# The routing stage between output projection and experts: reordered operations, and two token gathers issued first

### What is the reference?

```python
h = h + merged @ w_out
p_group = jax.nn.softmax(xf @ w_rg + b_rg, axis=-1)          # xf = rms_norm(h, norm_ffn)
g_sel = jnp.argmax(p_group, axis=-1)
p_g = jnp.max(p_group, axis=-1, keepdims=True)
e_logits = (xf @ w_re + b_re).reshape(-1, N_GROUPS, EXPERTS_PER_GROUP)
e_logits = jnp.einsum('tge,tg->te', e_logits, jax.nn.one_hot(g_sel, N_GROUPS))
top_p, top_i = lax.top_k(jax.nn.softmax(e_logits, axis=-1), TOP_K)
w = p_g * top_p / jnp.sum(top_p, axis=-1, keepdims=True)
gates = jnp.einsum('tk,tke->te', w, jax.nn.one_hot(g_sel[:, None] * 4 + top_i, N_EXPERTS))
act = silu(einsum('td,edf->tef', x, w_eg)) * einsum('td,edf->tef', x, w_eu) * gates[..., None]
y = jnp.einsum('tef,efd->td', act, w_ed)
```

### What was edited?

- Mixing: the last tile is done in halves. TensorE ends columns 0 to 511 first, and VectorE adds the residual to them; the transposes and logits of tile 7 and the first four transposes of tile 8 stand between the parts of the second half's matmuls.
- Routing: the operations for the gates (softmax sums, reciprocals, products) stand behind the table. The nine adds for the running sum over tiles are one scan over (expert, tile) that restarts at each expert by a multiplier of 0. The two mask products and their sums are one operation each over both choices; the block's start is folded into another operation. The comparisons for the table read bfloat16 operands (float32 before); those for the block parts are one operation for both choices. The multiplication by the tile number moves from GpSimd to VectorE, that by the lane is one ScalarE operation.
- The owners of blocks 0 and 1 are made alone, ahead of the table (semaphore `two_owned`), and SyncE loads the first weights on them. The other owners and the number of block pairs are made behind the table.
- GpSimd gathers the rows of blocks 0 and 1 right behind each other; block 1 goes to `xg_second`, which lies in the room of the down weights of odd blocks.
- ScalarE splits the gate's weights ahead of the exponentials.

```diff
+                def mix(n, half, ks=range(KD)):
+                    pe.wait_ge(m_lowered, 2 * n + 2)
...
+                    for k in ks:
...
+                    return mm
+
+                def turn_last(half):
+                    n = NT - 1
+                    pe.wait_ge(half_ready, half + 1)
+                    wait(pe, h_copied, 2 * (n - 1) + half + 1)
+                    for j in range(4 * half, 4 * half + 4):
+                        mm = pe.transpose(tx[:, half, P * (j % 4):P * (j % 4) + P], h[:, n, P * j:P * j + P], c["ident"][:, :])
+                    mm.then_inc(h_turned, 1)
...
+                    pe.wait_ge(h_copied, 2 * n + (1 if n == NT - 1 else 2))
...
+                        if n == NT - 1 and k == KD // 2:
+                            pe.wait_ge(h_copied, 2 * n + 2)
...
+                for n in range(NT - 1):
+                    mix(n, 0)
+                    mix(n, 1).then_inc(mixed, 1)
...
+                n = NT - 1
+                mix(n, 0).then_inc(half_mixed, 1)
+                turn_rows(n - 1)
+                mix(n, 1, range(0, KD // 2))
+                route(n - 1)
+                turn_last(0)
+                mix(n, 1, range(KD // 2, KD)).then_inc(mixed, 1)
+                turn_last(1)
+                route(n)
...
+                    if n == NT - 1:
+                        dve.wait_ge(half_mixed, 1)
+                        dve.tensor_tensor(h[:, n, 0:512], om[:, 0, :], xr[:, n % 2, 0:512], ALU.add).then_inc(half_ready, 1)
+                        take_logits(n - 1)
+                        copy_last(0)
+                        dve.wait_ge(mixed, n + 1)
+                        dve.tensor_tensor(h[:, n, 512:D], om[:, 1, :], xr[:, n % 2, 512:D], ALU.add).then_inc(half_ready, 1)
+                        copy_last(1)
+                        return
...
+                fresh = counts["fresh"][:, :].rearrange("p (e n) -> p e n", n=NT)
+                pool.memset(fresh[:, :, 0:1], 0.0)
+                pool.memset(fresh[:, :, 1:NT], 1.0)
+                for n in ("block", "row"):
+                    pool.tensor_copy(counts[n + "_b"][:, :], counts_i[n][:, :])
...
+        M12 = spare(NT * NE, 2 * NT * NE).rearrange("p (k n e) -> p k n e", k=2, n=NT)
+        M_flat, S_flat = spare(NT * NE * 3, NT * NE), spare(NT * NE * 6, NT * NE)
+        M, S = (x.rearrange("p (e n) -> p n e", n=NT) for x in (M_flat, S_flat))
+        nb = sb("nb", [P, NE])
+        before = sb("before", [P, NE + 1])
...
+        part_b, row_b = (sb(n, [P, 2, NT], BF16) for n in ("part_b", "row_b"))
...
+        xg, xg_second = (cols(lo * D, 2 * D)[0:ROWS, :].rearrange("p (t n) -> p t n", t=2) for lo in (12, 10))
...
+        def over_blocks(e, step, begun=False):
+
+            if begun:
+                step(0, 0, 0, None)
             e.wait_ge(owned, 1)
             pairs = e.value_load(owner[0:1, SLOTBLOCKS:SLOTBLOCKS + 1], min_val=0, max_val=PAIRS - LEAST_PAIRS) + LEAST_PAIRS
-            step(0, 0, 0, None)
+            if not begun:
+                step(0, 0, 0, None)
...
+                sp.wait_ge(two_owned, 1)
+                over_blocks(sp, step, begun=True)
...
             def _(pool):
-                for k in two:
-                    pool.wait_ge(at_part_made, k + 1)
-                    pool.tensor_tensor(token[:, k, :, 0, :], at_part[:, k, :, :],
-                                       tiles[:, :].unsqueeze(2).to_broadcast([P, NT, SB2]), ALU.mult).then_inc(tiles_made, 1)
-
                 def gather(b, u):
-                    wait(pool, turned, TG * b, pool_turns)
+                    second = isinstance(b, int) and b == 1
+                    if not second:
+                        wait(pool, turned, TG * b, pool_turns)
                     pool.tensor_copy(index[:, u, :], table[:, ds(2 * b, 2)]).then_inc(indexed, 1)
                     wait(pool, indexed, b + 1, pool_turns)
                     for t in two:
-                        pool.indirect_dma_start(out=xg[:, t, :], out_offset=None, in_=dram["x_rows"],
+                        pool.indirect_dma_start(out=(xg_second if second else xg)[:, t, :], out_offset=None, in_=dram["x_rows"],
                                                 in_offset=bass.IndirectOffsetOnAxis(ap=index[:, u, t:t + 1], axis=0))\
-                            .then_inc(x_loaded, 16)
+                            .then_inc(x_second_loaded if second else x_loaded, 16)
...
+                    if last != "end" and behind(b):
...
                 gather(0, 0)
+                gather(1, 1)
...
+                    second = isinstance(b, int) and b == 1
+                    src = xg_second if second else xg
+                    if 0 in groups and second:
+                        pe.wait_ge(x_second_loaded, 32)
+                    elif 0 in groups:
+                        pe.wait_ge(x_loaded, 32 * b if behind(b) else 32)
...
+                ranks = rank[:, 0:NT * NE].rearrange("p (n e) -> p n e", e=NE)
+                pe.matmul(cp[:, 0:NE], c["ones"][:, :], S[:, NT - 1, :], start=True, stop=True)
+                pe.matmul(ranks, c["keep_stick"][:, :], M[:, :, :], start=True, stop=False, skip_group_check=True)
+                pe.matmul(ranks[:, 1:NT, :], c["ones"][:, :], S[:, 0:NT - 1, :], start=False, stop=True, skip_group_check=True)\
+                  .then_inc(counted, 1)
+                pe.wait_ge(lanes_made, 1)
...
+                act.wait_ge(to_act, 1)
+                act.activation(gs[:, :, :], ge[:, :, :], ACT.Exp)
+                act.activation(w1[:, :], m1[:, :], ACT.Exp).then_inc(from_act, 1)
+                act.wait_ge(at_part_made, 1)
+                act.activation(token[:, :, :, 1, :].rearrange("p k n b -> p (k n) b"),
+                               at_part[:, :, :, :].rearrange("p k n b -> p (k n) b"), ACT.Copy, scale=lane[:, :]).then_inc(lanes_made, 1)
                 copies(0, 0)
...
-                first_max(G, m1, gh)
-                t(dve.tensor_tensor(ge[:, :, :], G, bc(m1[:, :]), ALU.subtract))
-                dve.sem_inc(to_act, 1)
-                dve.wait_ge(from_act, 1)
-                t(dve.tensor_reduce(pg[:, :], gs[:, :, :], AX.X, ALU.add))
-                t(dve.reciprocal(pg[:, :], pg[:, :]))
-
+                f = lambda x: x[:, :, :, :].rearrange("p n g e -> p n (g e)")
+                kn = lambda x: x[:, :, :, :].rearrange("p k n b -> p (k n) b")
+                first_max(G, mg, gh)
                 t(dve.tensor_tensor(t16[:, :, :, :], E4, gh[:, :, :].unsqueeze(3).to_broadcast([P, NT, NG, EG]), ALU.mult))
                 t(dve.tensor_reduce(le[:, :, :], t16[:, :, :, :].rearrange("p n g e -> p n e g"), AX.X, ALU.add))
                 first_max(le[:, :, :], m1, oh1)
                 t(dve.scalar_tensor_tensor(out=l2[:, :, :].rearrange("p n e -> p (n e)"), in0=oh1[:, :, :].rearrange("p n e -> p (n e)"),
                                            scalar=NEG, in1=le[:, :, :].rearrange("p n e -> p (n e)"), op0=ALU.mult, op1=ALU.add))
                 first_max(l2[:, :, :], m2, oh2)
-
-                t(dve.tensor_tensor(m1[:, :], m2[:, :], m1[:, :], ALU.subtract))
-                dve.sem_inc(to_act, 1)
-                dve.wait_ge(from_act, 2)
-                t(dve.tensor_scalar(den[:, :], w1[:, :], 1.0, None, ALU.add))
-                t(dve.reciprocal(den[:, :], den[:, :]))
-                t(dve.tensor_tensor(gates[:, 0, :], den[:, :], pg[:, :], ALU.mult))
-                t(dve.tensor_tensor(gates[:, 1, :], gates[:, 0, :], w1[:, :], ALU.mult))
-
                 for Mk, oh in ((M1, oh1), (M2, oh2)):
                     t(dve.tensor_tensor(Mk[:, :, :, :], gh[:, :, :].unsqueeze(3).to_broadcast([P, NT, NG, EG]),
                                         oh[:, :, :].unsqueeze(2).to_broadcast([P, NT, NG, EG]), ALU.mult))
-                f = lambda x: x[:, :, :, :].rearrange("p n g e -> p n (g e)")
                 t(dve.tensor_tensor(M[:, :, :], f(M1), f(M2), ALU.add))
-                t(dve.memset(S[:, 0, :], 0.0))
-                for n in range(NT):
-                    t(dve.tensor_tensor(S[:, n + 1, :], S[:, n, :], M[:, n, :], ALU.add))
+                t(dve.tensor_tensor_scan(S_flat, counts["fresh"][:, :], M_flat, 0.0, ALU.mult, ALU.add))
                 dve.sem_inc(chosen, 1)
 
+                t(dve.tensor_tensor(ge[:, :, :], G, bc(mg[:, :]), ALU.subtract))
+                t(dve.tensor_tensor(m1[:, :], m2[:, :], m1[:, :], ALU.subtract))
+                dve.sem_inc(to_act, 1)
+                t(dve.memset(before[:, 0:1], 0.0))
+
                 dve.wait_ge(counted, 1)
-                t(dve.tensor_copy(cnt[:, :], cp[:, 0:NE]))
-                t(dve.tensor_tensor(cmp[:, :, :], cnt[:, :].unsqueeze(2).to_broadcast([P, NE, NT]),
+                t(dve.tensor_tensor(cmp[:, :, :], cp[:, 0:NE].unsqueeze(2).to_broadcast([P, NE, NT]),
                                     counts["step"][:, :].unsqueeze(1).to_broadcast([P, NE, NT]), ALU.is_gt))
```

(126 more changed lines are left out.)

22 lines of the change are left out of this document (2 added, 20 removed).

### What did one profiled run look like?

How to read it: one execution, slowest core, us unless ns; L and a number is a source line. 1 busy time by engine, 2 the same in 40 slices (tenths; PEclk the granted TensorE clock), 3 DMA queues, 4 the chain that set the end, 5 groups by cost and what they waited for, 6 DMA issues and landing times. The chain is left out here.

```text
span 1335.2 us, 19682 instructions
## 1 busy us (share of the span) xinstructions
PE 1217.0 (91%) x7464; PEld 962.1 (72%) x7464; DVE 609.1 (46%) x1096; ACT 508.2 (38%) x1078; POOL 116.2 (9%) x196
## 2 busy tenths in 40 slices
PE   6999999999988999887869999269999999989997
PEld 4878888887655656555547888268999999957776
DVE  5733664210355455697854333633333333323443
ACT  5622323221555565666664333322222222213221
POOL 2000000000000000000034000121111111013110
PEclk9999999999999999998989999569999999989999
DMA  8623453414555666444189841267888788733231
GB/s 295 194 69 99 136 156 103 132 48 152 195 178 183 213 207 167 158 161 128 35 271 241 265 173 48 79 179 266 273 276 262 258 256 268 240 117 103 106 108 47
DMA packets 100400, 228.41 MB, mean 171 GB/s; under 512 B 23018, under 2 KB 50677, under 8 KB 94176
## 3 DMA queue, kind: packets, MB, share of 16 engines
q1 hardware_dynamic: 77631, 161.26, 36.0%
q0 software_dynamic: 16160, 53.50, 13.9%
q10 hardware_dynamic: 6528, 12.58, 3.6%
HBM read 171.55 MB, written 57.71 MB: 172 GB/s over the span
## 5 line engine op out<-in xcount | busy, mean ns | idle before, releaser
L1745 PE MATMUL moe_gu<-moe_xT,moe_room 128*128 128x208 f32 x1024 | 189.6, 344 | 0.6 <-ACT moe_xT L1847 0.6
L438 PE MATMUL zp<-w_low,x_high 128*128 128x512 f32 x432 | 175.5, 406 | 11.8 <-DVE w_low L586 9.5
L1745 PEld LDWEIGHTS moe_gu<-moe_xT,moe_room 128*128 128x128 f32 x1024 | 183.3, 193 | 2.7 <-ACT moe_xT L1847 0.9
L438 PE MATMUL zp<-w_high,x_low 128*128 128x512 f32 x432 | 171.7, 397 | 0.0
L438 PE MATMUL zp<-w_high,x_high 128*128 128x512 f32 x432 | 171.5, 397 | 0.0
L521 ACT ACTIVATE z<-zp,ssx 128x512 f32<-128x512 f32 x54 | 37.2, 689 | 205.0 <-PE zp L438 205.0
L1014 PE MATMUL heads_turn<-ident,heads_prob 128*128 128x128 f32 x596 | 89.1, 283 | 23.8 <-ACT heads_probT L1083 23.2
L438 PEld LDWEIGHTS zp<-w_low,x_high 128*128 128x128 f32 x432 | 81.9, 190 | 32.3 <-DVE x_low L581 11.7
L1083 ACT ACTIVATE heads_probT<-heads_turn 128x512 f32<-128x512 f32 (+2 forms) x136 | 71.7, 544 | 81.9 <-PE heads_turn L1014 81.8
L1945 DVE COPY moe_y<-moe_yp 104x512 f32<-104x512 f32 x64 | 44.3, 692 | 118.2 <-PE moe_yp L1757 118.2
L438 PEld LDWEIGHTS zp<-w_high,x_high 128*128 128x128 f32 x432 | 81.9, 189 | 19.7
(11 more groups left out here) (315 smaller groups left out, 2106.3 us busy)
## 6 DMA issues: line engine op xcount, KB each, us to landing
moe_room<-in_w_gu SPq DMA_DIRECT2D x16, 2048.0 KB, 9.8
moe_room<-in_w_ed POOLq DMA_DIRECT2D x16, 1024.0 KB, 11.2
scratch_grouped<-z POOLq DMA_DIRECT2D x32, 416.0 KB, 22.8
scratch_grouped<-moe_y SPq DMA_DIRECT2D x16, 832.0 KB
h<-in_w_in ACTq DMA_DIRECT2D x24, 512.0 KB, 4.9
scratch_qkT<-ring SPq DMA_DIRECT2D x36, 256.0 KB, 2.6
heads_ckT<-in_cache_kT SPq DMA_DIRECT2D x9, 1024.0 KB, 5.0
heads_cv<-in_cache_v SPq DMA_DIRECT2D x9, 1024.0 KB, 5.0
```

Of the source, the lines that this page charges most:

```text
L438: mm = pe.matmul(zp[:, U % 3, :], xs[:, k, n * P:n * P + P], ws[g % 2][:, k, :], start=(k == 0 and i == 0), stop=(k == KD - 1 and i == 2))
L1745: mm = pe.matmul(gu[:, u, side, BS * f:BS * f + BS], wgu[u][:, k, DE * side + P * f:DE * side + P * f + P], xT[u][:, k, :], start=(k == 0 ...
```

### How long did it take before?

| | before |
|---|---|
| median time | 1335.17 us |
| profiled execution: time, span | 1336.78 us, 1335.2 us |
| TensorE busy | 1217.0 us (91%) |
| VectorE busy | 609.1 us (46%) |
| ScalarE busy | 508.2 us (38%) |
| GpSimd busy | 116.2 us (9%) |
| mean granted TensorE clock | 0.965 |
| the slice 834 to 868 us: TensorE busy, granted clock, DMA | 0.2, 0.5, 79 GB/s |
| the slice 868 to 901 us: TensorE busy, granted clock, DMA | 0.6, 0.6, 179 GB/s |

### Did it help?

Faster: a run takes 1.1% less time than it did.

The changed kernel takes 1320.53 us (median of 4 runs, 1318.78 to 1323.08) against 1334.99 us (median of 4, 1334.48 to 1335.35): the ratio is 0.9892, with a 95% interval of 0.9877 to 0.9908, so it is 14.5 us or 1.1% faster. Its profiled execution took 1323.08 us with a span of 1321.5 us. The runs lie further apart than those of before; the mean granted clock of TensorE in them was 0.971 to 0.975, and 0.965 in the profiled execution of before.

The account below looks back on a forecast made before the run. Bound taken: the serial chain from the last mixing tile to the first expert, where TensorE waits. Gains of 8.5 us for block 0 (10 less 1.5), 4.5 second gather, 1 clock: 14 us, giving 1321.2 us; 8 in 10 between 1316.5 and 1327.

Parts of the forecast that it names:

- The second gather moved up: Behind block 0's rows: the second gather is in time, so TensorE's 4.51 us wait for block 1's rows goes; 4.5 us.
- The clock's part: Block 0's matmuls, at half clock before (16 in 5.2 us): without the gap the clock may rise sooner, 1 us.
- The chain to the table: From the mixing's last tile to the routing table: the table was to come 10 us earlier.
- halves of the last tile: End of the mixing: done by halves, the last tile's logits come about 1.7 us earlier.
- gates moved away and one scan: Routing: gate operations go behind the table (1.0 + 1.4 us), one scan replaces ten small operations; 4.0 us in all.
- from counts to comparisons: Routing: 2.3 us for all owners, 0.2 for a copy, 0.4 for starts, 0.4 by fused passes; 3.3 us.
- comparisons: Before the table: 5.75 us to become 4.6 with tile product and first two owners on VectorE; 1.1 us less.
- Shared DMA: Table to block 0's rows: first weights, issued only about 4 us earlier, share DMA with the first gather; 1.5 us charged.
- The rival forecast: First gather creeps behind 2 MB of weights, burst holds back block 1: over 15 us lost, about 1338 us; slower 0.02.

### Why was the prediction right, and where its terms were off?

The forecast was 1321.2 us, 14 us less than before, and 1320.53 was measured, 14.5 us less. The main cause is the one it named: a shorter serial chain up to block 0's rows, and no second wait behind it. Between the last tile of the mixing and the first experts nothing overlaps, so every microsecond taken out of the chain is one of the whole: the two traces differ by 14.9 us in this stretch and by 0.2 us behind it. Of these, 8.8 us come from the chain to the table and 6.5 from the second gather, and 0.7 are lost between table and rows. That the total came so close is in part luck: the chain gave 1.2 us less than forecast, the second gather and the clock gave 1.0 more, and sharing the DMA engines cost 0.8 less.

- **The second gather moved up.** Expected were 4.5 us for the wait for block 1's rows and 1 us for the clock. The wait went from 4.51 us to none, and from block 0's rows to its last matmuls the time fell by 6.5 us. The kernel before with this alone was 7.7 us faster (ratio 0.9942). The wait was forecast rightly. The clock's part was too small, and its reason was not quite right: the clock was to rise sooner without the gap, but it rose 9.5 us behind block 0's rows and not 8.2. What was won is that it stayed: before, it had risen ahead of the gap and fell to 0.50 within it. So the second group of 16 matmuls took 3.00 us at a granted clock of 1.00 in place of 4.71 at 0.63, and the transposes ahead of it 0.9 in place of 1.65; the first group took 0.7 longer.
- **The chain to the table.** Expected: 10 us with the halves; measured: 8.8. With the routing chain of before, and the halves and both gathers kept, the kernel was 6.0 us slower than the changed one. By terms:
  - halves of the last tile: 1.7 expected, 2.3 measured. The last 16 router matmuls took 2.02 us at a granted clock of 1.00 and not 3.60 at 0.50. This was not in the sum. In the 5 us ahead of them TensorE was idle once, for 0.79 us, where before it was idle twice, for 0.74 and 0.95 us; that this is why the clock stayed up is not shown. Against it, the routing's first operation starts 0.3 us later behind the logits. With the last tile whole again, and the rest of the change kept, the last logits came 2.3 us later and the table 1.9 us, counted from the logits of the last tile but two; the kernel's 2.8 us more (1323.13 us) lie within the intervals;
  - gates moved away and one scan: 4.0 expected; from the chain's first operation to the end of the running sum 9.9 us became 6.1, so 3.8;
  - from counts to comparisons: 3.3 expected, 6.35 became 3.08, so 3.3;
  - comparisons: 1.1 expected, and none came. This is the step that failed. They took 5.75 us before and 5.9 after, where the forecast had 4.6. At the pace of the first round of before (0.72 and 1.13 us) the two rounds of comparisons alone are 3.7 us, as they were after (1.28 and 2.41), which leaves 0.9 for the tile product and the first two owners, and these took 2.0. The forecast does not say what was to be faster. The 16-bit operands are not: the comparison of 1080 elements took 1.28 us with bfloat16 operands and 1.28 with float32, the two of 936 took 2.41 in both, and the time of the kernel stayed (1320.13 us). What was won by taking GpSimd off (the second round of comparisons took 1.38 and 2.07 us beside it; the 1.13 us one of the first round ran beside it too, and there it was GpSimd's multiplication that took 2.09 us, against 1.09 for its twin) was spent on the tile product, 1.28 us, now on VectorE, and on the first two owners, 0.75.
- **Shared DMA.** Expected was a charge of 1.5 us, since the weights now start 6 us ahead of the gather and not 10. Measured: 8.6 us from the table to the rows became 9.4, so 0.7. GpSimd's index copy took 0.4 us more (0.61 us beside VectorE in place of 0.18), but the gather's issue followed it 0.4 us sooner; the 0.7 lie between the issue of the first gather and TensorE, 7.35 us before and 8.02 after. Whether the shorter lead of the weights is the cause does not show: with that lead and both gathers the other kernels have 7.33 and 7.82 us, with the old lead and both gathers 7.43 and 7.83, and with the short lead and one gather 6.95 and 7.58.

The rival forecast, a burst of weights and gathers that holds up both blocks and makes the kernel slower, did not occur: block 1's rows and weights were there when TensorE came to them.

The comparison's rate fits what the Trainium skill states in "Vector Engine (DVE) Microarchitecture Reference", section "Performance modes — why throughput varies by op and dtype": two results a cycle need a step of one on every operand, and one element read again and again by a two-source operation with 2-byte operands ran at the single rate. Here one operand of `is_equal` repeats each element over the row that it is compared with, and the trace agrees: 1.28 us for 1080 elements at either width.

With the second gather put back the changed kernel lost 7.5 us, more than the 6.5 that the two traces show for it, and in its trace TensorE waited 7.68 us for block 1's rows, where the kernel before had 4.51. A hazard had come in that the kernel before had missed by chance: a GpSimd copy of 0.18 us took 4.42 and ended with VectorE's split of the gate weights. In the kernel before, this copy began 0.1 us ahead of the split's end and took 0.18 us. Made early, that copy was quick (0.18 us), but the next GpSimd instruction took 4.26 us beside the same split. The Trainium skill, "GPSIMD Engine Reference", section "Key points", says that GpSimd shares its SBUF interfaces with VectorE and meets contention with instructions of two SBUF inputs, as the split's are. The runs agree that it can happen, but not always: in the kernel before with two gathers and nothing else, GpSimd's instructions beside the first half of the same split took 1.53 us at most, and the issue of the down weights' load, beside its second half, 0.80 us, as it does elsewhere. What makes the difference is open, and no run took the split itself away.

### What carries over to other kernels?

Where one serial chain stands between two busy stages, count what is truly needed for the next stage's first transfer and move the rest behind it; then look at the second transfer, whose wait costs more than its length, because the matmuls behind the gap can run at the low clock. Narrow operands gained nothing in a broadcast comparison here (1.28 us at either width), so a forecast should price it by the rows of the wide one. A shortened chain can slide a small instruction of one engine beside a long one of another: list what will newly overlap.

### What did the runs show of the hardware?

- In a gap of 4.5 us the granted clock of TensorE was 0.79 (1.00, then 0.50 from 2.6 us into it) and behind it 0.63: 16 matmuls of 208 columns took 4.71 us. With gaps of 7.68 and 4.81 us in two other kernels they took 4.45 and 5.06; in each of the five kernels without a gap, 3.00.
- GpSimd instructions of 0.18 and 1.0 us took 4.42 and 4.26 us beside the second half of a run of 16 VectorE operations with two SBUF inputs, and ended within 0.9 us of its end; others beside the same run, in the other kernels, took no longer than 1.53 us.
- With 2 MB of weights issued 6 us ahead of the first row gather and a second gather 3 us behind it, the first took 7.3 to 8.0 us from issue to TensorE in three traces, against 7.35 with 10 us between the weights and one gather. One such gather took 6.95 and 7.58 us in two traces with the weights 6 us ahead, so a difference below 1 us cannot be told.
